# Two reordered steps in the attention layer of a two-layer streaming encoder: half projections of the first two frame tiles, and the first scores one group ahead of their values

## The chip, the cores and the metric

The kernel runs on one Trainium2 chip, on all 8 of its NeuronCores. Every core runs the same program on its own 1024 new frames (plus a halo of 192 earlier ones) and on 2 of the 16 running streams; no core talks to another. The metric is the device time of the slowest core in microseconds (us). A core has a matmul engine (TensorE, PE in the profile; its weight loads are PEld), VectorE (DVE), ScalarE (ACT), GpSimd (POOL) and SyncE (SP), each with its own instruction stream, and 16 DMA engines that all queues share. The engines wait for each other through semaphores only.

## What is computed

```python
# layer 0: sliding-window attention (window = 3 chunks of 64 frames), layer 1: Conformer convolution
h = x @ w_in;  q, k, v, g = split(h)             # 2048 -> 2048 + 512 + 512 + 2048
q, k = partial_rope(q), partial_rope(k)
s = (q . k) * 64**-0.5                           # masked to chunks c-2, c-1, c
p = exp(s) / (sum(exp(s)) + exp(sink))
y = ((p @ v) * silu(g)) @ w_out
x = layer_norm(alpha * x + y)
# layer 1
a, b, g = split(x @ w_in1);  u = a * sigmoid(b)
c = layer_norm(depthwise_conv31(u) + bias)
x = layer_norm(alpha * x + (silu(c) * silu(g)) @ w_out1)
```

The outputs are the encoded frames and the newest keys, values and convolution rows for the next step.

## The kernel before

A core holds 1280 slots of frames, 10 tiles of 128. The attention layer's input projection (stage A) goes through ten blocks of 512 weight columns: block 0 is K, block 1 is V, blocks 2 to 5 are Q, blocks 6 to 9 are the gate. Three weight buffers `Wc` rotate. A block of weights is 2 MB of bf16 and comes in two transfers, k rows 0 to 7 (semaphore `wa_ld`) and 8 to 15 (`wb_ld`).

One list, made by `stage_a()`, orders stage A for all engines: each engine walks the same list and issues its part of each entry. The entries are:

- `("x", p)`: TensorE transposes frame tile p (16 transposes of 128 x 128 into the one PSUM tile `psT`); ScalarE (even p) or VectorE (odd p) copies `psT` to `B1`. The next transposes wait for that copy.
- `("tok", ...)`: TensorE projects one frame tile on one block, 16 matmuls of 512 columns into `psA`; ScalarE takes it out of PSUM; for K and Q, VectorE rotates it and GpSimd casts it.
- `("half", ...)`: the first 8 of the 16 matmuls of such a tile; the `tok` entry with `halved` set then issues only the other 8. The list before uses this in the Q blocks only.
- `("flush", ...)`: transposes of two rotated tiles, and VectorE's copies.
- `("score", k)` and `("value", k)`: attention group k of 76 (a pair of heads of 64 new frames, or of a running stream). The score is 4 matmuls; ScalarE takes their exponentials in 4 instructions; the value is 8 matmuls on them, two of which are the denominators; VectorE (or, for every second group in the Q blocks, ScalarE) inverts these, and VectorE multiplies.
- `("gate", ...)`: one gate projection, 16 matmuls of 368 columns.

`attend()` is called once in each place for attention work, behind a `tok`, `half` or `gate`. Before, its first call issues score 0, score 1 and value 0 in a row; each later call issues score k+1 and value k. On TensorE a score waits for the exponentials of the score before it (three `pS` banks), a value for its own exponentials.

At the start GpSimd issues the transfers in this order, and the queue serves them in it: frame tile 0, block 0 first half, frame tile 1, block 0 second half, frame tiles 2 to 6, then tiles 7, 8 and 9 (each once an earlier tile is transposed), and blocks 1 and 2. TensorE's list begins x 0, tok 0, x 1, x 2, tok 1, x 3, tok 2.

In `group()` (the matmuls of L613) only the first tile of a block waits for the block's transfers:

```python
            if first and k0 == 0:
                pe.wait_ge(wa_ld[blk % 3], 16 * (blk // 3 + 1))
            if c >= 2 and k0 == 0:
                pe.wait_ge(*FREE[c - 2])
            for kk in range(k0, k1):
                if first and kk == 8:
                    pe.wait_ge(wb_ld[blk % 3], 16 * (blk // 3 + 1))
```

Behind stage A follow the output projection with its layer norm, the convolution layer's projections with the depthwise convolution (545 to 1000 us), and its output projection with the last layer norm.

Of the kernel before, what the change touches and what calls it, by code (L numbers as in the profile page):

```python
# [50 lines left out]
def attn_items():  # L51

    items = []
    for jj in range(4):
        for j in range(2, 19):
            if j % 2 == 0:
                i1, i2 = j // 2 - 1, j // 2
            else:
                i1, i2 = (j - 1) // 2, (j - 3) // 2
            items.append(("p", i1, i2, j, jj, 64, 64 * j - 128))  # L60
        for b in range(2):
            items.append(("s", b, 9, 19 + b, jj, 16, 1024 + 64 + 32 * b))
    return items


def stage_a():

    ev, pending, done, settled = [], [], {}, {}
    num = {"c": 0, "t": 0, "r": 0, "f": 0, "e": 0, "m": 0, "ns": 0, "nv": 0}
    items = attn_items()

    def flush(n):
        batch = pending[:n]
        ev.append(("flush", num["f"], num["e"], batch))
        num["f"] += 1  # L80
        for entry in batch:
            num["e"] += 1
            done[entry[:3]] = num["e"]
        del pending[:n]

    def start(kind, j, i):
        ev.append(("half", num["c"], kind, j, i))

    def tok(kind, j, i, halved=False):
        ev.append(("tok", num["c"], num["t"], kind, j, i, num["r"], halved))  # L90
        num["c"] += 1
        num["t"] += 1
        if kind != "v":
            pending.append((kind, j, i, num["r"]))
            num["r"] += 1
            if len(pending) == 3:
                flush(2)

    def gate(j, g, c0, n):
        ev.append(("gate", num["c"], num["m"], j, g, c0, n))  # L100
        num["c"] += 1
        num["m"] += 1

    def ready(k):
        kind, _, _, j, jj, _, _ = items[k]
        return k < len(items) and ("q", jj, j // 2 if kind == "p" else 9) in settled

    def score():
        ev.append(("score", num["ns"]))
        num["ns"] += 1  # L110

    def attend(queries):
        k = num["nv"]
        if k == len(items) or not ready(k):
            return
        if num["ns"] == k:
            score()
        if num["ns"] == k + 1 < len(items) and ready(k + 1):
            score()
        ev.append(("value", k, queries and k % 2 == 1))  # L120
        num["nv"] += 1

    ev.append(("x", 0))
    for i in range(10):
        if i == 1:
            ev.append(("x", 1))
        if 1 <= i < 9:
            ev.append(("x", i + 1))
        tok("k", 0, i)
    ev.append(("end", 0))  # L130
    for i in range(10):
        tok("v", 0, i)
        if i == 1:
            flush(2)
        if i == 8:
            pending.extend([("c", 0, 0, 0), ("c", 0, 1, 0)])
            flush(2)
    ev.append(("end", 1))
    for j in range(4):
        for i in range(1, 10):  # L140
            settled.update(done)
            double = j >= 1 and i % 3 == 0
            if double:
                start("q", j, i)
                attend(True)
            tok("q", j, i, double)
            attend(True)
        ev.append(("end", 2 + j))
    for j in range(4):
        order = [(g, b) for g in range(4) for b in GATE_BLOCKS]  # L150
        if j == 3:
            order = [(g, b) for b in GATE_BLOCKS for g in range(4)]
        for g, (c0, n) in order:
            settled.update(done)
            gate(j, g, c0, n)
            if pending:
                flush(min(2, len(pending)))
            attend(False)
        assert num["nv"] >= min(19 * (j + 2), len(items))
        ev.append(("end", 6 + j))  # L160
    assert num["nv"] == len(items)
    return ev, done


def build_nc():
    nc = bass.Bass("TRN2", target_bir_lowering=False)
    pe, act, dve, pool, sp = nc.tensor, nc.scalar, nc.vector, nc.gpsimd, nc.sync
# [222 lines left out]
    def sem(name):  # L390
        return nc.alloc_semaphore(name=name)
# [23 lines left out]
    xT_pe, xT_act, xT_dve = sem("xT_pe"), sem("xT_act"), sem("xT_dve")  # L415
# [24 lines left out]
    ut_pe, ut_act = sem("ut_pe"), sem("ut_act")  # L440

    EV, EVAC = stage_a()
    ITEMS = attn_items()
    NI = len(ITEMS)
# [157 lines left out]
    def tensor_engine():  # L602
        pe.wait_ge(const_dve, 1)
        def group(c, blk, lhsT, rhs, cols=512, k0=0, k1=16):
            first = c in (0, AFTER[0], AFTER[1], AFTER[2], AFTER[3], AFTER[4], AFTER[5], AFTER[6], AFTER[7], AFTER[8])
# [7 lines that stand above are left out]
                ins = pe.matmul(psA[c % 2][:, 0:cols], lhsT=lhsT(kk), rhs=rhs(kk), start=(kk == 0), stop=(kk == 15))  # L613
            if k1 == 16:
                ins.then_inc(proj_pe, 1)
# [40 lines left out]
        for ev in EV:  # L656
            if ev[0] == "x":
                p = ev[1]
                pe.wait_ge(xb_ld[p % NX], 16 * (p // NX + 1))
                if p >= 1:  # L660
                    pe.wait_ge(*((xT_act, p // 2 + 1) if p % 2 else (xT_dve, p // 2)))
                for kk in range(16):
                    ins = pe.transpose(out=psT[:, kk * 128:(kk + 1) * 128],
                                       in_=xb16[p % NX][:, kk * 128:(kk + 1) * 128], identity=identb[:])
                ins.then_inc(xT_pe, 1)
            elif ev[0] == "half":
                _, c, kind, j, i = ev
                group(c, blk, lambda kk: B1[:, kk, i * 128:(i + 1) * 128], lambda kk: Wc[blk % 3][:, kk, :], k1=8)
            elif ev[0] == "tok":
                _, c, t, kind, j, i, r, halved = ev  # L670
                if kind == "k":
                    pe.wait_ge(*((xT_dve, i // 2 + 1) if i % 2 else (xT_act, i // 2 + 1)))
                group(c, blk, lambda kk: B1[:, kk, i * 128:(i + 1) * 128], lambda kk: Wc[blk % 3][:, kk, :],
                      k0=8 if halved else 0)
            elif ev[0] == "gate":
                _, c, m, j, g, c0, n = ev
                group(c, blk, lambda kk: Wc[blk % 3][:, kk, g * 128:(g + 1) * 128], lambda kk: B1[:, kk, c0:c0 + n], n)
            elif ev[0] == "flush":
                _, f, e, batch = ev
                if e >= 1:  # L680
                    pe.wait_ge(qT_dve, e)
                for s, (kind, j, i, r) in enumerate(batch):
                    if kind == "c":
                        pe.wait_ge(ck_ld[i], 16)
                    else:
                        pe.wait_ge(q16_pool, r + 1)
                    src = ck16[i] if kind == "c" else t16[r % 4]
                    for q in range(4):
                        ins = pe.transpose(out=psQ[:, s * 512 + q * 128:s * 512 + (q + 1) * 128],  # L689
                                           in_=src[:, q * 128:(q + 1) * 128], identity=identb[:])  # L690
                ins.then_inc(qT_pe, 1)
            elif ev[0] == "score":
                scores(ev[1])
            elif ev[0] == "value":
                values(ev[1])
            else:
                blk += 1
# [713 lines left out]

    sync_engine()
    tensor_engine()
    scalar_engine()
    vector_engine()
# [119 lines left out]
```

## Time and profile before

| | |
|---|---|
| median of 3 runs | 1180.26 us (1178.85 to 1182.1) |
| the profiled execution, its own time | 1178.53 us |
| its span on the slowest core (core 4) | 1177.5 us |
| spans of the 8 cores | 1170.9 to 1177.5 us |
| TensorE matmul busy | 1104.4 us (94%) |
| VectorE, ScalarE, GpSimd busy | 594.1, 437.4, 348.6 us |
| stage A, opening (0 to 35 us): TensorE busy | 13.2 us of 35 |
| stage A, 130 to 440 us: TensorE busy | 307.6 us of 310 |

The share of busy time says which engine carries the kernel; the timeline of that engine says where it stood still and what ended each wait (the name behind the arrow). The tables of windows also have the granted clock of TensorE, 1.00 for 2.4 GHz and 0.50 for 1.2 GHz.

### The profile page before, as it was taken

What the parts mean: (1) busy time and instruction counts of PE and PEld (TensorE: products, weight loads), DVE (VectorE), ACT (ScalarE), POOL (GpSimd) and SP (SyncE); (2) the same over time, 40 slices, a digit from 0 to 9 for tenths busy, and PEclk for the clock granted to TensorE, in tenths of its full rate; (3) what the DMA queues carried; (4) which work ended last, traced back from release to release, by engine and by line L of the source; (5) the groups of instructions that cost most, each with busy time, mean ns of one, the idle gap of its engine ahead of it and who ended that gap; (6) DMA issues with size and microseconds to landing.
All of it is one profiled execution on the core that took longest, in us unless ns stands there. A gap on an engine that the chain in (4) does not pass through costs nothing.

```text
span 1177.5 us, 20707 instructions; the slowest of 8 cores (1170.9 to 1177.5 us)
## 1 busy us (share of the span) xinstructions
PE 1104.4 (94%) x7112; PEld 624.3 (53%) x7168; DVE 594.1 (50%) x1119; ACT 437.4 (37%) x918; POOL 348.6 (30%) x315
## 2 busy tenths in 40 slices
PE   3999999999999999999999999999999999469996
PEld 1554444445555554444566666666666666324442
DVE  0421566766878626777402332322222236379996
ACT  1221455666555311222312222222222224357773
POOL 2221111122233330000004443333334446116565
PEclk8999999999999999999999999999999999879998
DMA  9995452284754386335356998776666775962333
GB/s 146 163 161 94 61 73 37 38 114 66 109 73 65 98 166 130 143 143 150 104 77 93 155 131 121 113 115 97 94 99 104 103 115 104 156 201 107 117 116 143
DMA packets 103153, 132.40 MB, mean 112 GB/s; under 512 B 5294, under 2 KB 92078, under 8 KB 97998
## 3 DMA queue, kind: packets, MB, share of 16 engines
q0 software_dynamic: 66448, 69.54, 44.8%
q1 hardware_dynamic: 36604, 61.54, 17.4%
q8 instruction: 60, 0.98, 0.3%
q14 instruction: 41, 0.34, 0.1%
HBM read 172.03 MB, written 29.70 MB: 171 GB/s over the span
## 4 chain that ended last, share of the span: by engine, by line
PE 83%; DVE 6%; issue 4%; DMA 4%; ACT 1%; DVEq 0%; POOL 0%; SPq 0%; ACTq 0%; POOLq 0%
PE psA L613 27%; PE pC L725 10%; PE pa L742 10%; PE pb L742 10%; PE pg L742 10%; PE pc L754 5%; PE pE L829 2%; PE pS L631 2%; DMA cs<-cst 2%; DMA W<-wina 2%; PE pOD L649 2%; DVE x32e L1025 2%; DVE zt L1231 1%; PE psQ L689 1%; DVE x32e L1035 1%
## 5 line engine op out<-in xcount | busy, mean ns | idle before, releaser
L613 PE MATMUL psA<-W,B 128*128 128x512 bf16 x866 | 203.2, 386 | 13.3 <-DMA W<-wina 10.5
L613 PEld LDWEIGHTS psA<-W,B 128*128 128x128 bf16 x896 | 84.7, 99 | 115.0 <-issue 24.5
L1341 POOL TENSOR_TENSOR E<-cmask,wpolys 128x1152 bf16<-128x1152 bf16 x64 | 133.8, 2121 | 3.0 <-PE pc L754 2.7
L742 PE MATMUL pa<-x1T,cw 128*128 128x368 bf16 (+1 forms) x768 | 127.5, 319 | 0.3 <-issue 0.3
L742 PE MATMUL pb<-x1T,cw 128*128 128x368 bf16 (+1 forms) x768 | 125.8, 316 | 0.0
L613 PE MATMUL psA<-B,W 128*128 128x368 bf16 x768 | 125.8, 319 | 0.0
L742 PE MATMUL pg<-x1T,cw 128*128 128x368 bf16 (+1 forms) x768 | 125.5, 316 | 0.0
L829 PE MATMUL pE<-Wk,G 128*128 128x512 bf16 x438 | 97.0, 379 | 3.4 <-DVE x32e L1025 2.7
L742 PEld LDWEIGHTS pa<-x1T,cw 128*128 128x128 bf16 x768 | 75.2, 98 | 43.5 <-issue 0.4
L742 PEld LDWEIGHTS pb<-x1T,cw 128*128 128x128 bf16 x768 | 74.7, 97 | 42.3
L613 PEld LDWEIGHTS psA<-B,W 128*128 128x128 bf16 x768 | 72.3, 98 | 46.8 <-issue 6.1
L742 PEld LDWEIGHTS pg<-x1T,cw 128*128 128x128 bf16 x768 | 74.7, 97 | 41.5
L1133 DVE RECIPROCAL rD<-Dsb 128x256 f32<-128x256 f32 (+1 forms) x55 | 89.2, 1622 | 9.7 <-DVE Dsb L1122 9.6
L1169 DVE SCALAR_TENSOR_TENSOR S<-pc,consts_sb,S 128x280 f32<-128x280 f32 x64 | 32.5, 509 | 114.5 <-ACT sq L937 114.1
L922 ACT ACTIVATE sig<-pb 128x368 f32<-128x368 f32 (+1 forms) x48 | 22.7, 472 | 168.0 <-PE pb L742 168.0
L754 PE MATMUL pc<-Up,E 128*128 128x280 bf16 x576 | 79.1, 282 | 3.1 <-DVE S L1169 2.9
L1300 POOL CAST t<-t 128x512 bf16<-128x512 f32 x46 | 28.3, 614 | 179.1 <-DVE t L1094 179.1
L1155 DVE SCALAR_TENSOR_TENSOR Ust<-sig,pa 128x368 bf16<-128x368 f32 x32 | 17.2, 538 | 122.3 <-ACT sig L922 122.3
L829 PEld LDWEIGHTS pE<-Wk,G 128*128 128x128 bf16 x448 | 43.4, 98 | 57.3 <-issue 5.9
L1171 DVE TENSOR_TENSOR S<-S,sq 128x280 f32<-128x280 f32 x64 | 73.5, 1148 | 0.0
L1306 POOL TENSOR_TENSOR B<-tg,B 128x368 bf16<-128x368 f32 x48 | 42.3, 882 | 102.7 <-DVE tg L1111 102.7
L874 ACT ACTIVATE P<-pS,consts_sb 128x256 bf16<-128x256 f32 (+1 forms) x152 | 70.6, 464 | 0.0
(152 smaller groups left out, 1489.3 us busy)
## 6 DMA issues: line engine op xcount, KB each, us to landing
cw<-cwin POOLq DMA_DIRECT2D x16, 1536.0 KB, 18.2
W<-wina POOLq DMA_DIRECT2D x20, 1024.0 KB, 15.7
x32c<-xcat SPq DMA_DIRECT2D x9, 1024.0 KB, 5.0
x1s<-x32c SPq DMA_DIRECT2D x9, 1024.0 KB, 4.0
x32e<-x1s SPq DMA_DIRECT2D x8, 1024.0 KB, 5.8
y_p<-x32e SPq DMA_DIRECT2D x8, 1024.0 KB, 4.0
xb<-xcat POOLq DMA_DIRECT2D x10, 512.0 KB, 25.0
us<-Ust SPq DMA_DIRECT2D x64, 72.0 KB, 8.3
```

Of the source, the lines that this page charges most:

```text
L613: ins = pe.matmul(psA[c % 2][:, 0:cols], lhsT=lhsT(kk), rhs=rhs(kk), start=(kk == 0), stop=(kk == 15))
L725: ins = pe.matmul(pC[(g + 2) % 6][0:m, :], lhsT=B2[:, kk, c0:c0 + m], rhs=W[:, kk, :], start=(kk == 0), stop=(kk == 15))
L742: ins = pe.matmul(phases(p[it % 2], n), lhsT=cw[ct % 2][:, kk, col * 128:(col + 1) * 128], rhs=x1T[:, kk, :, t0:t0 + n], start=(kk == 0), ...
L754: ins = pe.matmul(pc[k % 2][:, 0:NC], lhsT=E4[k % NE][:, 4 * (8 - j):4 * (8 - j) + 4, :], rhs=Up[ct % 3][:, b, j:j + NC], start=(j == 0), ...
L829: ins = pe.matmul(pE[cg][0:m, :], lhsT=h_tile(kk), rhs=Wk[kk][:, cg * 512:(cg + 1) * 512], start=(kk == 0), stop=(kk == 15))
L874: act.activation(out=P2[k % 2][:, h * n4:(h + 1) * n4], in_=pS[u % 3][:, 256:256 + n4], func=AF.Exp, bias=kmB[:, bcol:bcol + 1], scale=0.1 ...
L1133: dve.reciprocal(out=rD[:, 0:n4], in_=Dsb[:, 0:n4]).then_inc(rcp_dve, 1)
L1169: dve.scalar_tensor_tensor(out=S1[:], in0=pc[k % 2][:, 0:NC], scalar=bpoly[:, k:k + 1], in1=S1[:], op0=OP.add, op1=OP.add).then_inc(s1_dve, 1)
L1171: dve.tensor_tensor(out=S2[:], in0=S2[:], in1=sq[k % 2][:], op=OP.add).then_inc(s2_dve, 1)
L1300: pool.tensor_copy(out=t16[r % 4][:], in_=t32[r % 2][:]).then_inc(q16_pool, 1)
L1306: pool.tensor_tensor(out=att, in0=tg[m % 2][:, 0:n], in1=att, op=OP.mult).then_inc(gated_pool, 1)
L1341: pool.tensor_tensor(out=E4[k % NE][:], in0=cmask[:].unsqueeze(1).broadcast_to([128, 36, 32]), in1=wpoly[:, k, :].unsqueeze(2).broadcast_t ...
```

## The change

It alters the order list and one wait. In the list, x 0 is followed by the first half of tile 0, then x 1 and the first half of tile 1; the second half of tile 0 follows, then x 2, the second half of tile 1, x 3, and all goes on as before. On TensorE the half entry of the K block gets the wait for the copy of its tile, which only the tok entry had. In `attend()` the first call issues score 0 alone; each later call issues score k+1 and value k as before, so that every value comes one call later, and the last value has a call of its own. The number of instructions of each kind stays the same.

```diff
@@ stage_a(), attend() and the first entries
-        if num["ns"] == k:
+        if num["ns"] == 0:
             score()
+            return
         if num["ns"] == k + 1 < len(items) and ready(k + 1):
             score()
         ev.append(("value", k, queries and k % 2 == 1))
         num["nv"] += 1
 
-    ev.append(("x", 0))
+    for i in range(2):
+        ev.append(("x", i))
+        ev.append(("half", i, "k", 0, i))
     for i in range(10):
-        if i == 1:
-            ev.append(("x", 1))
         if 1 <= i < 9:
             ev.append(("x", i + 1))
-        tok("k", 0, i)
+        tok("k", 0, i, i < 2)
@@ tensor_engine()
             elif ev[0] == "half":
                 _, c, kind, j, i = ev
+                if kind == "k":
+                    pe.wait_ge(*((xT_dve, 1) if i % 2 else (xT_act, 1)))
                 group(c, blk, lambda kk: B1[:, kk, i * 128:(i + 1) * 128], lambda kk: Wc[blk % 3][:, kk, :], k1=8)
```

TensorE's order at the start, before (`psT<-identb,xb` are transposes of a frame tile, `psA<-W,B` the projection, `psQ` a flush):

```order
L663 MATMUL psT<-identb,xb_0_69 128x128 x16
L613 MATMUL psA<-W_45,B_43 128x512 x16
L663 MATMUL psT<-identb,xb_1_70 128x128 x16
L663 MATMUL psT<-identb,xb_2_71 128x128 x16
L613 MATMUL psA<-W_45,B_43 128x512 x16
L663 MATMUL psT<-identb,xb_3_72 128x128 x16
```

The same stretch of TensorE with the change (its lines stand one further down, at L664 and L614):

```order
L664 MATMUL psT<-identb,xb_0_69 128x128 x16
L614 MATMUL psA<-W_45,B_43 128x512 x8
L664 MATMUL psT<-identb,xb_1_70 128x128 x16
L614 MATMUL psA<-W_45,B_43 128x512 x16
L664 MATMUL psT<-identb,xb_2_71 128x128 x16
L614 MATMUL psA<-W_45,B_43 128x512 x8
L664 MATMUL psT<-identb,xb_3_72 128x128 x16
```

The 16 in the middle are 8 of tile 1 (first half of the weights) and 8 of tile 0 (second half): tile 1's transposes and 8 of its matmuls have moved ahead of the first matmul that needs the weights' second half.

TensorE at the first attention group, before (`psQ` is the flush that makes its queries ready, `pS` scores, `pOD` values):

```order
L689 MATMUL psQ<-identb,t_3_66 128x128 x4
L613 MATMUL psA<-W_47,B_43 128x512 x16
L631 MATMUL pS<-B_44,KT 128x256 x8
L649 MATMUL pOD<-P_0_78,V 64x256
L650 MATMUL pOD<-P_0_79,V 64x256
```

And with the change:

```order
L692 MATMUL psQ<-identb,t_3_66 128x128 x4
L614 MATMUL psA<-W_47,B_43 128x512 x16
L632 MATMUL pS<-B_44,KT 128x256 x4
L614 MATMUL psA<-W_47,B_43 128x512 x16
L692 MATMUL psQ<-identb,t_0_63 128x128 x4
L692 MATMUL psQ<-identb,t_1_64 128x128 x4
L632 MATMUL pS<-B_44,KT 128x256 x4
L650 MATMUL pOD<-P_0_78,V 64x256
L651 MATMUL pOD<-P_0_79,V 64x256
```

Eight score matmuls in a row have become four, a whole projection and a flush, and four; the first value stands behind these.

## Rows read from the trace of the kernel before

**Rows 1.** The page, busy us (share of the span) xinstructions of each engine.
```profile
PE 1104.4 (94%) x7112; PEld 624.3 (53%) x7168; DVE 594.1 (50%) x1119; ACT 437.4 (37%) x918; POOL 348.6 (30%) x315
```
**Rows 2.** Waits of TensorE, whole span: us in total, times, longest.
```profile
PE psA L613 <- DMA W<-wina: 10.5, 2, 5.8
...
PE pE L819 <- DMA Wk<-cwout: 9.9, 1, 9.9
```
**Rows 3.** Timeline of core 4, opening: start us, us, engine, line [idle before].
```profile
9.41 1.86 PE L663 MATMUL psT<-identb,xb 128*128 128x128 bf16 x16 [9.41 <-DMA xb<-xcat]
...
15.96 3.57 PE L613 MATMUL psA<-W,B 128*128 128x512 bf16 x8 [4.69 <-DMA W<-wina]
...
25.32 3.57 PE L613 MATMUL psA<-W,B 128*128 128x512 bf16 x8 [5.79 <-DMA W<-wina]
...
28.69 1.61 PE L663 MATMUL psT<-identb,xb 128*128 128x128 bf16 x16
...
32.13 1.05 PE L663 MATMUL psT<-identb,xb 128*128 128x128 bf16 x16 [1.84 <-DVE B L1069]
...
33.28 1.88 ACT L844 ACTIVATE B<-psT 128x2048 bf16<-128x2048 bf16 x1 [3.70 <-PE psT L663]
...
36.48 1.06 PE L663 MATMUL psT<-identb,xb 128*128 128x128 bf16 x16
```
**Rows 4.** Windows of core 4: busy of each engine, then granted clock, DMA share, GB/s.
```profile
30.00:31.00 1.00, 0.29 (x6) 0.12 (x3) 0.90 (x6) 0.00 (x0) 0.17 (x1) 1.00 0.94 143
...
126.00:127.00 1.00, 1.00 (x4) 0.30 (x2) 1.00 (x1) 0.00 (x0) 0.00 (x0) 0.50 1.18 119
```
**Rows 5.** Issues of frame tiles (timeline), then us to landing: tile 1, 2, pair 2+3.
```profile
3.21 0.57 POOL L1276 DMA_DIRECT2D xb<-xcat  x1
...
4.62 2.72 POOL L1276 DMA_DIRECT2D xb<-xcat  x5
...
xb<-xcat POOLq DMA_DIRECT2D x1, 512.0 KB, 15.7
...
xb<-xcat POOLq DMA_DIRECT2D x1, 512.0 KB, 23.6
...
xb<-xcat POOLq DMA_DIRECT2D x2, 512.0 KB, 25.0
```
**Rows 6.** Blocks 1 and 2: issues, landing of block 1's second half, TensorE there.
```profile
34.25 3.53 POOL L1262 DMA_DIRECT2D W<-wina  x4
...
W<-wina POOLq DMA_DIRECT2D x1, 1024.0 KB, 29.8
...
68.90 10.31 PE L613 MATMUL psA<-W,B 128*128 128x512 bf16 x47
```
**Rows 7.** Timeline of TensorE, core 4, first attention groups and a later tile.
```profile
121.92 0.61 PE L631 MATMUL pS<-B,KT 64*128 64x256 bf16 x6
...
123.67 0.38 PE L631 MATMUL pS<-B,KT 64*128 64x256 bf16 x2 [1.14 <-ACT P L874]
...
124.61 0.31 PE L649 MATMUL pOD<-P,V 128*64 128x256 bf16 x2 [0.57 <-ACT P L874]
...
125.19 5.31 PE L613 MATMUL psA<-W,B 128*128 128x512 bf16 x16
...
136.23 3.63 PE L613 MATMUL psA<-W,B 128*128 128x512 bf16 x16
```
**Rows 8.** Timeline of TensorE, core 1: its second K tile.
```profile
33.85 5.12 PE L613 MATMUL psA<-W,B 128*128 128x512 bf16 x16
```
**Rows 9.** Waits of TensorE, core 4, 130 to 440 us: all of them.
```profile
PE psA L613 <- issue: 1.9, 12, 0.2
```
**Rows 10.** Timeline of core 4, a half entry in a Q block and the next call.
```profile
252.96 0.48 ACT L874 ACTIVATE P<-pS,consts_sb 128x256 bf16<-128x256 f32 x1
...
254.01 0.31 PE L649 MATMUL pOD<-P,V 128*64 128x256 bf16 x2
...
257.29 0.42 ACT L884 ACTIVATE rD<-rD 128x256 f32<-128x256 f32 x1
```

## The prediction

> **What bounds the kernel now.** I read the busy table first: TensorE is busy 1104.4 us of a span of 1177.5 us, the next engine 594.1 [rows 1]. So the other engines matter only where TensorE waits for them, and the table of TensorE's waits comes second. Its largest entry in stage A is the weights' transfer, 10.5 us in two waits [rows 2]. The timeline of the opening shows both [rows 3]: 8 matmuls run from 15.96 us, when the first half of block 0 is there; then TensorE stands 5.79 us until the second half lets the next 8 start at 25.32. After them come tile 1's transposes (28.69), a wait of 1.84 for VectorE's copy, tile 2's transposes (32.13), the projection of tile 1 and tile 3's transposes (36.48). From there on TensorE has no wait up to the first attention group, where two stand in a row, both for exponentials: 1.14 us before the fourth score pair and 0.57 before the first value [rows 7]. Behind it, from 130 to 440 us, its only idle time is 1.9 us in 12 pieces of 0.16 that no engine ends [rows 9]. So stage A is TensorE's own stream with two holes, and the change goes at both.
>
> **The change, part 1: the opening.** Nothing is added on any engine and no transfer is moved in the queue; TensorE's order alone differs. I follow it on core 4.
> - Half of tile 0: starts at 15.96 as before. These 8 take 3.37 us up to the next instruction (25.32 to 28.69, the same 8 at the same pace) [rows 3], so tile 1's transposes can start at 19.3. Their data are there: issued 3.21, landed 15.7 later, 18.9 [rows 5].
> - Half of tile 1 waits for VectorE's copy. Before, 3.44 us lay between the start of tile 1's transposes and the first instruction behind the copy (28.69 to 32.13) [rows 3]; the same here gives 22.8. Its 8 matmuls take 3.37 us at that pace and 1.75 at the pace of 47 such in 10.31 us [rows 6]: it ends between 24.5 and 26.2.
> - Second half of tile 0: not before 25.3. At the fast pace it ends at 27.0 to 27.9.
> - Tile 2's transposes need their frames: issued 4.62, landed 23.6 later, 28.2 [rows 5]. They take 1.06, so they end at 29.3, and ScalarE's copy, which took 1.88 [rows 3], ends at about 31.3. The second half of tile 1 runs under it, to 31.0.
> - Tile 3's transposes need that copy (31.3) and their frames. The five tiles were issued 0.54 us apart, and the pair of tiles 2 and 3 has a median of 25.0, so tile 3 took 26.4: 5.16 + 26.4 = 31.6 [rows 5].
>
> So tile 3 starts at **31.6** where it started at 36.48: **4.9 us** earlier. This is also the upper bound, since the queue does not run faster than before. The lower bound: if every matmul and transpose up to there runs at the slow pace, half of tile 1 ends at 26.2, the second half of tile 0 at 29.6, tile 2's transposes (1.86 [rows 3]) at 31.5, the second half of tile 1 at 34.8: 1.7 us earlier. I take 4.9, because on core 4 the pace had doubled before 5 us of unbroken work were over (25.32 to 30.0, granted clock 1.00 in the window from 30 [rows 4]), and here TensorE works without a break from 15.96 to 21.
>
> What is late next? From tile 3 on a tile takes 4.35 us of TensorE or more (32.13 to 36.48) [rows 3] and a frame transfer 3.4 (28.2 to 31.6), so TensorE falls behind the queue again. Block 1's second half was issued as the second of the four in 34.25 + 3.53, at 35.15, and landed 29.8 later, at 65.0; it is needed 24 matmuls into the row at 68.90, at 74.1 [rows 6]. With the gain that is 69.2: 4.2 us to spare. GpSimd's issues for blocks 1 and 2 hang on tile 2's transposes and move ahead with them; its casts, queued behind those issues, end before 36 us, when the flush wants them. I cost these at nothing. The reordering of VectorE's list (copy of tile 1 before rotation of tile 0) costs nothing either: that rotation is wanted by the flush only, behind tile 2's projection.
>
> The Trainium skill says, in "TensorE: Matmul & The Clock Gate", section "Part 4: PE-mode transpose", that the full clock does not engage for transposes. This trace disagrees: 16 transposes took 1.86 us at 9.41 and 1.05 at 32.13 [rows 3]. By that rule tile 2's would end at 30.1, the copy at 32.1, tile 3 would start at 32.1, and the sum below would be 0.5 us smaller.
>
> **Part 2: the first attention group.** Score 0 now stands alone, and a projection with a flush (4 us) lies between it and score 1, another score away from value 0. Before, the exponentials of score 0 were all done by 124.61, 2.7 us after the score began at 121.92 [rows 7]; 4 us now cover them, and both waits go, 1.14 + 0.57 = **1.7 us** [rows 7]. Behind these waits the next projection took 5.31 us where 16 such matmuls take 3.63 [rows 7], and the granted clock read 0.50 in that stretch [rows 4]: another **1.7 us** on core 4. I expect it to go, since nothing makes TensorE pause there any more; the low bound is that it stays, or comes elsewhere. Cores 2, 4 and 6 pay these 1.7 us here; cores 0, 1, 3 and 5 pay them in the opening instead (core 1: 5.12 us for its second tile [rows 8]), behind the wait for VectorE's copy. So nearly every core has one such dip, and both waits that precede one are cut.
>
> The later calls: every value moves one call down, and score k+1 still stands ahead of value k in the same call, so a value has as long for its exponentials as before. What shifts is which value falls to ScalarE: the odd ones, now in the calls behind a half entry, the shortest. There the slack is smallest: the fourth exponential ended at 252.96 + 0.48 = 253.44 and the value began at 254.01 [rows 10], 0.57 us. ScalarE adds two instructions of 0.42 [rows 10] there, but after the exponentials in its order. The bounds are nothing and 0.84 - 0.57 = 0.3 us in each of 9 half entries, 2.4 us; I take nothing, as no wait for ScalarE stands in this stretch at all [rows 9]. The last value moves one gate down; the gate products that need it come two gates later.
>
> **Sum.** 4.9 + 1.7 + 1.7 = 8.3 us. Against the profiled execution that is 1178.53 - 8.3 = 1170.2; the median of the runs lies 1.7 above this execution, so the forecast is 1180.26 - 8.3 = **1171.9 us**. All that follows hangs on TensorE's progress, the late transfers too: the output weights for which it waits 9.9 us [rows 2] are issued once TensorE has finished the last gate projection. So I let the whole gain through.
>
> **The rivals.**
> - *A dip in the opening.* The changed opening has short waits of its own: 1.6 us for the copy, about 1 each for the weights and tile 2, under 1 for tile 3. Cores 0, 1, 3 and 5 lost their clock behind the single wait for the copy. If the slowest core dips at tile 2 or 3, it loses 1.7 again: 6.6 gained, 1173.6. For it: four of eight cores did. Against: there is more matmul work between the waits than before. 0.20.
> - *The opening stays slow or the frames land later* (they share memory with seven cores that now work differently): the lower bound of 1.7 instead of 4.9, with part 2 in full: 5.1, so 1175.1. 0.09.
> - *The opening's gain is given back* to something that does not move with TensorE, a transfer above all: block 1 or a later one. Then part 2's 3.4 are left, 1176.9, which is no change that can be measured. Against it: 4.2 us to spare at block 1, and later blocks are issued by TensorE's progress. 0.12.
> - *Slower: the shifted values starve.* Place: the 33 calls in the Q blocks. Price: the 0.57 us wait for exponentials that now shows once [rows 7], in each of them: 33 x 0.57 = 18.8, less 8.3, so 10.5 slower, 1190.8. It decides from 0.25 us a call (8.3 / 33). Against it: the distance from score to value has not shrunk, and the stretch has no such wait [rows 9]. 0.05.
> - That the change doesn't do what it says can be left out: the order of instructions shows both moves.
>
> **How the numbers follow.** The forecast has 0.54. A measurement of this kernel can tell about 0.3%, 3.5 us, from no change: faster means below 1176.7. The forecast and the first two rivals lie there, 0.83, and a little of the third: 0.84. The rest of the third is within 0.3%: 0.11. Slower: 0.05. The range reaches from the forecast less the spread of the medians (the three runs lie 3.3 apart) to the third rival: 1169 to 1177. It leaves out the slower rival, and some on either side.
>
> **What would show it.** In the opening: half of tile 0 at 16, transposes of tile 1 at 19.3, half of tile 1 near 23, second half of tile 0 at 25.3, tile 3 near 31.6. The wait for weights should read 4.7 + about 1 instead of 10.5. Near 115 us, one score alone, no wait for exponentials, and all projections of Q at 3.6 us. From 130 to 440 us still no wait for ScalarE or VectorE. It is wrong if tile 3 starts at 34 or later, if one core shows a projection of 5 us in the first 40 us, or if a value waits for exponentials behind a half entry.

## The result and the profile after

The changed kernel takes **1171.56 us** (median of 6 runs, 1170.42 to 1173.5), the kernel before 1179.22 in the same comparison (6 runs, 1178.85 to 1182.1). The ratio is **0.9935**, 95% interval 0.9925 to 0.9945: 7.7 us less. Executions in which cores of one die ran longer at a lower granted clock (in the comparisons below up to 1383 us in all) are left out of every ratio.

The slowest core of the profiled execution is now core 2 (span 1172.5). To compare like with like I read core 4 again, whose span went from 1177.5 to 1169.9. First the busy table of the page, of core 2. It answers to [rows 1] and hardly differs, since the change moves work and waits and adds nothing:

```profile
PE 1105.3 (94%) x7111; PEld 624.3 (53%) x7168; DVE 595.4 (51%) x1120; ACT 436.2 (37%) x916; POOL 348.6 (30%) x315
```

Some waits of TensorE on core 4 (us in total, times, longest):

```profile
PE psT L664 <- DMA xb<-xcat: 11.6, 3, 9.4
...
PE psA L614 <- DMA W<-wina: 5.7, 2, 5.0
...
PE psA L614 <- DVE B L1072: 1.5, 1, 1.5
```

The wait for weights fell from 10.5 [rows 2] to 5.7. What is left of it is the first half's 4.95 and 0.75 for the second. New are 2.2 us for frame tiles 2 and 3 (11.6 less the first tile's 9.4) and 1.5 for VectorE's copy, which cost 1.8 before. No wait for exponentials is in the table any more. The timeline of core 4's opening answers to [rows 3]:

```profile
16.18 3.57 PE L614 MATMUL psA<-W,B 128*128 128x512 bf16 x8 [4.95 <-DMA W<-wina]
19.55 1.91 PE L664 MATMUL psT<-identb,xb 128*128 128x128 bf16 x16
...
22.94 1.89 PE L614 MATMUL psA<-W,B 128*128 128x512 bf16 x8 [1.48 <-DVE B L1072]
25.58 1.89 PE L614 MATMUL psA<-W,B 128*128 128x512 bf16 x7 [0.75 <-DMA W<-wina]
...
28.94 1.05 PE L664 MATMUL psT<-identb,xb 128*128 128x128 bf16 x16 [1.48 <-DMA xb<-xcat]
...
30.09 1.88 ACT L847 ACTIVATE B<-psT 128x2048 bf16<-128x2048 bf16 x1 [1.94 <-PE psT L664]
...
32.44 1.05 PE L664 MATMUL psT<-identb,xb 128*128 128x128 bf16 x16 [0.71 <-DMA xb<-xcat]
```

The two idle pieces of 5.79 and 1.84 us [rows 3] have become four of 1.48, 0.75, 1.48 and 0.71, and the second half of tile 0 runs in 1.89 us where it took 3.57. Tile 3's transposes start at 32.44 instead of 36.48. The landings of tile 2, and of tiles 2 and 3 together, from issues at 4.62 and 5.16 as in [rows 5], were a little later than before:

```profile
xb<-xcat POOLq DMA_DIRECT2D x1, 512.0 KB, 24.1
...
xb<-xcat POOLq DMA_DIRECT2D x2, 512.0 KB, 25.6
```

So tile 3 took 2 x 25.6 - 24.1 = 27.1 us and landed at 32.3, 0.7 us later than in the first trace. The first attention groups, against [rows 7]:

```profile
117.88 0.39 PE L632 MATMUL pS<-B,KT 64*128 64x256 bf16 x4
118.21 3.63 PE L614 MATMUL psA<-W,B 128*128 128x512 bf16 x16
...
122.22 0.40 PE L632 MATMUL pS<-B,KT 64*128 64x256 bf16 x4
122.54 0.31 PE L650 MATMUL pOD<-P,V 128*64 128x256 bf16 x2
```

The score stands alone, no piece of idle time is left, and the projection behind it takes 3.63 us, on this core and on all others.

Where the time went can be followed by milestones. The table is made from the timelines of all eight cores of each profiled execution (the experiments' rows are used below). A *dip* is a row of matmuls at the 1.2 GHz level behind a pause. In the opening it is counted where a core takes over 1 us longer from tile 2's transposes to tile 3's than the cores at the full pace; the second half of tile 0, slow behind the long wait for weights on every core of before, is not counted. At the attention group it is a tile of over 3.9 us where 3.6 is usual. "Third place" is at 575 to 590 us, explained under the last experiment.

| us, mean of 8 cores | tile 3 starts | first score to output projection | output projection starts | cores with a dip: opening, attention, third place |
|---|---|---|---|---|
| before | 37.97 | 312.76 | 436.18 | 4, 3, 5 |
| before, second trace | 37.13 | 312.97 | 435.56 | 2, 4, 6 |
| the change | 32.61 | 310.44 | 428.49 | 0, 0, 7 |
| opening alone | 31.87 | 313.17 | 430.48 | 0, 5, 6 |
| attention alone | 37.84 | 310.42 | 433.71 | 5, 0, 5 |
| last tile early | 32.18 | 310.22 | 427.84 | 0, 0, 0 |

At the output projection the change is 7.7 us ahead of the first trace of before and 7.1 ahead of the second; the median of the runs says 7.7. That the gain is passed on to the end is read from these medians. The profiled executions alone don't show it to the last microsecond: from the output projection to the end of its span a core takes 738.6 and 737.7 us in the two traces of before and 740.2 with the change, on average, and this execution of the change was its slowest of six (1173.5). From core to core the last 80 us vary by several us.

### The profile page after: what moved, and what is told of

Its sections match the earlier page's. It is cut to its first block, busy times and chain, and to the rows that moved or that the text cites. A ratio compares the mean times of both kernels' runs of the same rounds, so it can differ in the third digit from the quotient of the medians.

```text
span 1172.5 us, 20706 instructions; the slowest of 8 cores (1165.3 to 1172.5 us)
## 1 busy us (share of the span) xinstructions
PE 1105.3 (94%) x7111; PEld 624.3 (53%) x7168; DVE 595.4 (51%) x1120; ACT 436.2 (37%) x916; POOL 348.6 (30%) x315
## 4 chain that ended last, share of the span: by engine, by line
PE 78%; DMA 9%; DVE 6%; issue 4%; ACT 1%; POOL 0%; DVEq 0%; SPq 0%; ACTq 0%; POOLq 0%
PE psA L614 24%; PE pC L728 10%; PE pa L745 10%; PE pg L745 9%; PE pb L745 9%; PE pc L757 5%; DMA W<-waout 3%; PE pE L832 2%; DMA cw<-cwin 2%; DMA xb<-xcat 2%; PE pS L632 2%; DMA cs<-cst 2%; DVE x32e L1028 2%; PE pOD L650 2%; DVE zt L1234 1%
## 5 line engine op out<-in xcount | busy, mean ns | idle before, releaser
L614 PE MATMUL psA<-W,B 128*128 128x512 bf16 x865 | 200.2, 382 | 10.6 <-DMA W<-wina 6.4
L614 PEld LDWEIGHTS psA<-W,B 128*128 128x128 bf16 x896 | 83.9, 98 | 109.7 <-issue 17.7
L614 PE MATMUL psA<-B,W 128*128 128x368 bf16 x768 | 126.0, 320 | 0.0
L614 PEld LDWEIGHTS psA<-B,W 128*128 128x128 bf16 x768 | 72.2, 98 | 46.9 <-issue 6.3
## 6 DMA issues: line engine op xcount, KB each, us to landing
xb<-xcat POOLq DMA_DIRECT2D x10, 512.0 KB, 27.1
```

## The experiments

Ratios are to the kernel before, measured beside each kernel; its own median moved between 1176.85 and 1180.14, so ratios are compared, not times.

**1. The opening alone.** The changed kernel with the first attention call of before:

```diff
-        if num["ns"] == 0:
-            score()
-            return
+        if num["ns"] == k:
+            score()
```

> The opening of the change alone; the first attention call is that of before. Theory (the two parts add up, each by what its own waits cost): tile 3's transposes start near 32.4 us on core 4 as with the whole change, 4.0 us earlier than before; the two waits for exponentials (1.1 and 0.6 us) are back; time about 1179.2 - 4.0 to 5 = 1174.5 to 1175. On cores 0, 1, 3 and 5, which lost their clock in the opening before, tile 3 starts 6 us earlier, because no projection of 5 us stands there any more. Rival (each core pays one dip of the clock somewhere, and the dip only moves): the cores that paid in the opening before now pay at the first attention group, a projection of 5.3 us behind the waits on all or nearly all cores, and the pure gain is 4 us on every core. If instead cores 0, 1, 3, 5 have neither dip, the dips are separate. Second rival (the opening's gain is given back later): output projection's first matmul starts less than 3 us earlier than before on every core.

Measured: 1171.9 us beside 1177.95, ratio 0.9952 (0.9939 to 0.9964), 5.7 us less, somewhat more than the 4 to 5 expected. Tile 3 starts at 31.87 on average, and no core has a dip in the opening. At the attention group cores 0, 1, 2, 3 and 7 have one (4.79 to 5.31 us), cores 4, 5 and 6 none. The rival that each core pays exactly one dip somewhere falls: three cores pay in neither place. That the gain is given back falls too: the output projection starts 5.7 us earlier than in the first trace of before, 5.1 earlier than in the second.

**2. The attention part alone.** The kernel before, with the three lines of the first call taken from the change.

> The attention part of the change alone; the opening is that of before. Theory: both waits for exponentials are gone (1.7 us on every core), and so is the projection of 5.3 us on the cores that had it there (2, 4, 6). Cores 0, 1, 3, 5 still pay 1.5 to 1.9 us in the opening, so the slowest core gains about 1.7 to 3.4: time 1176 to 1177.5. Together with the opening alone the gains add up to the 7.7 of the whole change within 1.5 us. Rival (the shift of all later values costs something that the opening's gain hides): a gain under 1 us, and waits of TensorE for ScalarE or VectorE between 130 and 440 us.

Measured: 1175.14 us beside 1177.95, ratio 0.9979 (0.997 to 0.9988), 2.5 us less. From first score to output projection a core takes 310.33 to 310.65 us, as with the whole change; before, 312.07 or 312.08 without a dip. That is 1.4 to 1.7 us on every core. Five cores dip in the opening. No wait for ScalarE or VectorE from 130 to 440 us: the shift of the later values has no price that shows. The two ratios give 0.9952 x 0.9979 = 0.9931 for both, against 0.9935 measured: the parts add up.

**3. The kernel before, once more.**

> The kernel before, unchanged, for a second trace: which cores lose their clock in the opening and which at the first attention group. Theory (where the dip falls is a matter of phase): a different set of cores than in the first trace, and still a projection of 4.5 to 5.3 us in one of the two places on most cores. Rival (it belongs to the core): the same cores 0, 1, 3, 5 in the opening and 2, 4, 6 at the attention group.

1178.89 us. In this trace cores 6 and 7 dip in the opening, and cores 0, 5, 6 and 7 at the attention group; cores 1 to 4 nowhere up to there. A dip belongs neither to a core nor once to each: cores 6 and 7 pay twice, four cores not at all. Their opening took 12.3 us from the weights' second half to tile 3, where cores without a dip take 11.16.

What tells the cores apart in the opening does stand in the traces. In the first trace of before, tile 2's transposes on core 5, then on core 7:

```profile
32.89 1.87 PE L663 MATMUL psT<-identb,xb 128*128 128x128 bf16 x16 [2.35 <-DVE B L1069]
```

```profile
32.27 1.05 PE L663 MATMUL psT<-identb,xb 128*128 128x128 bf16 x16 [1.53 <-DVE B L1069]
```

Four traces have this opening (both of before, experiments 2 and 7), 32 cores in all. On the 12 that dip the wait for VectorE's copy was 2.01 to 2.35 us, on the 20 others 1.53 to 1.90. The wait was long where tile 1's transposes, just before it, had taken 1.06 to 1.44 us, and short where they had taken 1.55 to 1.91: a core whose clock had already risen there stood longer for the same copy, and lost the clock again. These are the figures of this opening and not a limit for others: at the third place cores waited the same 1.93 us with and without a dip.

**4. Only tile 1's transposes moved.**

```diff
-    for i in range(2):
-        ev.append(("x", i))
-        ev.append(("half", i, "k", 0, i))
+    ev.append(("x", 0))
+    ev.append(("half", 0, "k", 0, 0))
+    ev.append(("x", 1))
...
-        tok("k", 0, i, i < 2)
+        tok("k", 0, i, i < 1)
```

> The attention part as in the change; in the opening only tile 1's transposes move ahead of the second half of the weights, its first 8 matmuls stay behind tile 2's transposes with the other 8. Theory (what the opening gains is bounded by the landing of tiles 2 and 3 and the copy between them, so the moved half is worth little): second half of tile 0 at 25.5, tile 2's transposes at 28.9, tile 1's projection 29.8 to 33.3, tile 3's transposes at 33.3, 0.9 us later than with the whole change; so of the opening's 4.0 us the transposes bring 3.1. Rival (the half projection carries the gain, 8 matmuls of full value): tile 3 at 34.2 or later.

Its one comparable run took 1172.03 us, too few for a ratio; the reading goes by the trace. The timeline of TensorE on core 1:

```profile
20.02 1.29 PE L664 MATMUL psT<-identb,xb 128*128 128x128 bf16 x16
25.67 3.57 PE L614 MATMUL psA<-W,B 128*128 128x512 bf16 x8 [4.35 <-DMA W<-wina]
29.04 1.88 PE L664 MATMUL psT<-identb,xb 128*128 128x128 bf16 x16
30.74 3.62 PE L614 MATMUL psA<-W,B 128*128 128x512 bf16 x16
34.20 1.06 PE L664 MATMUL psT<-identb,xb 128*128 128x128 bf16 x16
```

Without the moved half a pause of 4.35 us is left, and behind it both the second half of tile 0 (3.57 where the change has 1.89) and tile 2's transposes (1.88 where it has 1.05) run at half the pace. The second half of tile 0 takes 3.4 to 3.6 us on all eight cores. Measured from the start of tile 0's second half to tile 3, the mean of the eight cores is 8.4 us; the change has 6.4, before has 11.16 without a dip. I had expected tile 3 only 0.9 us later; it is 1.2 later by the mean start, and 1.9 by this stretch. Neither of my two numbers was right: what I had left out is the clock behind the pause.

**5. Tile 2's frames ahead of the weights' second half,** with tile 2's transposes in the gap:

```diff
+    ev.append(("x", 2))
     for i in range(10):
-        if 1 <= i < 9:
+        if 2 <= i < 9:
             ev.append(("x", i + 1))
@@ gpsimd_engine()
         load_xb(1)
+        load_xb(2)
         load_wa(0, 1)
-        for p in range(2, NX):
+        for p in range(3, NX):
```

> The whole change, and GpSimd issues tile 2's frames ahead of the second half of block 0's weights; TensorE transposes tile 2 behind the half of tile 1, then come both second halves, then tile 3. Theory (tile 3's start is bounded by its own landing and by TensorE's work behind the weights): weights land at 28.7, the second halves run 28.8 to 32.2, tile 3's transposes start at 32.2 instead of 32.4, since its frames land near 31.9 in either order; time the same as with the change within 1 us. Rival (the waits that are left, 1.5 for tile 2 and 0.7 for tile 3, are what the order costs, and go with it): tile 3 starts 1.5 to 2 us earlier, near 30.5.

1172.02 us, ratio 0.9937 (0.9924 to 0.9949): the time is the change's, but not for the reason given. TensorE's timeline on core 4, then the granted clock in one window (the figure before DMA share and GB/s):

```profile
25.67 1.06 PE L665 MATMUL psT<-identb,xb 128*128 128x128 bf16 x16
29.91 4.72 PE L615 MATMUL psA<-W,B 128*128 128x512 bf16 x15 [3.19 <-DMA W<-wina]
34.47 1.06 PE L665 MATMUL psT<-identb,xb 128*128 128x128 bf16 x16
```

```profile
30.00:31.00 1.00, 1.00 (x3) 0.35 (x3) 0.00 (x0) 0.00 (x0) 1.00 (x2) 0.50 1.16 172
```

On all eight cores the two second halves behind the pause of 2.1 to 4.4 us took 4.7 to 6.4 us instead of 3.6, and tile 3 started at 34.0 to 36.3, not at 32.2. Both theories missed. The output projection starts 2.1 us later than with the change. The whole time is nevertheless the same: in this profiled execution one core dips in the third place, with the change seven do. What the rest is was not looked into; the last 80 us vary by several us from core to core.

**6. The other parity of ScalarE's divisions,** `k % 2 == 0` for `k % 2 == 1` in `attend()`:

> The whole change, but ScalarE divides the even attention groups of the Q blocks instead of the odd ones, which puts its divisions back behind the same calls as before the change. Theory (the shift costs nothing): TensorE waits for neither ScalarE nor VectorE between 130 and 440 us, the output projection starts within 0.3 us of the change's, time the same within 1 us. Rival (divisions behind the half entries cost a little): the output projection starts 1 to 2 us earlier than with the change.

1171.67 us, ratio 0.9936 (0.9923 to 0.995). From first score to output projection 310.21 us on average against 310.44: the shift as such costs at most 0.2 us.

The opening here is that of the change, and one core shows what the prediction's first rival feared. Core 3 waited 1.99 us for tile 2's frames, and the second half of tile 1 behind its transposes ran at half the pace:

```profile
30.02 1.05 PE L664 MATMUL psT<-identb,xb 128*128 128x128 bf16 x16 [1.99 <-DMA xb<-xcat]
30.91 3.56 PE L614 MATMUL psA<-W,B 128*128 128x512 bf16 x8
```

Its tile 3 started at 34.27, where the other seven cores have 31.7 to 33.0. It is one core of 32 in the four traces with this opening (the change, experiments 1, 6 and 10); on the 31 others no pause behind the first half of tile 0 was longer than 1.86 us.

**7. The pauses at the attention group filled.** To the kernel before are added matmuls whose results nobody reads:

```diff
+        def fill(n):
+            for kk in range(n):
+                pe.matmul(pOD[1][:], lhsT=B1[:, kk, 0:128], rhs=B1[:, kk, 0:512], start=True, stop=True)
@@ scores()
+                if u == 3:
+                    fill(5)
                 if u >= 3:
                     pe.wait_ge(P_act, u - 2)
@@ values()
+            if k == 0:
+                fill(2)
             pe.wait_ge(P_act, 2 * k + 2)
```

> The kernel before, with seven matmuls of 512 columns whose results nobody reads: five in the first wait for exponentials (1.14 us) and two in the second (0.57 us). Both pauses are then full of work of the same length. Theory (the long projection behind them is the clock, lost through the pauses): on no core a projection over 3.7 us behind the first group, and from the first score to the output projection 312.1 us on all eight cores, against 312.1 on cores without and 314.0 with the dip before. So the waits and the clock are separate prices, 1.7 us each. Rival (the dip comes from the small score and value matmuls or from the transposes, not from the pause): half of the cores still show 4.8 to 5.3 us there.

TensorE on core 4:

```profile
122.04 1.25 PE L619 MATMUL pOD<-B 128*128 128x512 bf16 x5
123.25 0.38 PE L637 MATMUL pS<-B,KT 64*128 64x256 bf16 x2
123.56 0.60 PE L619 MATMUL pOD<-B 128*128 128x512 bf16 x2
...
124.77 3.63 PE L613 MATMUL psA<-W,B 128*128 128x512 bf16 x16
```

The exponentials come no sooner, the time in the group is the same, and no core dips behind it: 312.07 to 312.29 us to the output projection on all eight. In the two traces of before seven of sixteen cores dipped here, in experiment 1 five of eight. The small score and value matmuls are still there, so they are not the cause. It is one run (1176.04 us beside 1176.85), so the saving shows in the trace and not in the time. The wait and the clock are two prices, and the second goes without touching the first.

**8. The pause of the fifth experiment filled:** ten such matmuls behind tile 2's transposes.

> Tile 2's frames ahead of the weights' second half, as in the run before, with ten matmuls of 512 columns that nobody reads behind tile 2's transposes, 2.2 us in a pause of 3.2 to 4.2 us. Theory (the pause alone turned the two second halves slow): the 16 matmuls behind the weights take 3.6 us instead of 4.7 to 6.4 on every core, and tile 3 starts 4.4 us after them in any case, near 32.4. Rival (something else slows them, as the copy or the transfers): they stay over 4.5 us.

On six cores the 16 matmuls take 3.61 us; on cores 2 and 7 they take 5.30. Core 2, then core 0:

```profile
23.99 2.32 PE L621 MATMUL pOD<-W,B 128*128 128x512 bf16 x10
28.31 5.30 PE L615 MATMUL psA<-W,B 128*128 128x512 bf16 x16 [2.00 <-DMA W<-wina]
33.44 1.06 PE L671 MATMUL psT<-identb,xb 128*128 128x128 bf16 x16
```

```profile
26.44 2.11 PE L621 MATMUL pOD<-W,B 128*128 128x512 bf16 x9
29.07 3.61 PE L615 MATMUL psA<-W,B 128*128 128x512 bf16 x16 [0.52 <-DMA W<-wina]
```

On core 2 the weights came later behind the added work, and 2.00 us of pause were left; core 7 had 2.21. The six cores that kept the clock had 0.52 to 1.89 left. So the pause did it, but little separates the two cases: 1.89 us on core 1 cost nothing and 2.00 on core 2 cost 1.7. The theory, 3.6 us on every core, held on six. Tile 3 starts at 32.63 on average, no sooner than with the change (32.61), and at 32.2 on the six cores without a dip, as in experiment 10 with the order of the change (32.18): no worth of the order of the two transfers shows. The one run took 1170.38 us.

**9. Experiment 4 with its pause filled.** Behind the wait for tile 1's copy stand eight matmuls that nobody reads, in the place of the moved half:

```diff
                 ins.then_inc(xT_pe, 1)
+                if p == 1:
+                    pe.wait_ge(xT_dve, 1)
+                    fill(8)
```

> Only tile 1's transposes moved, as before, but behind the copy of tile 1 come eight matmuls of the same size as the half projection that the change puts there; nobody reads them, and tile 1's projection stays whole. Measured from the start of the second half of tile 0 to tile 3's transposes: before 11.2 us on core 4, transposes moved 8.0 to 8.9, the whole change 6.9. Theory (the moved half works twice: it keeps the clock, and it takes 8 matmuls from the row behind): the second half of tile 0 runs in 1.9 us instead of 3.6, and the stretch is 7.6 to 7.9. Rival (the clock has no part in it): it stays at 8.0 to 8.9.

Core 4:

```profile
22.05 1.89 PE L620 MATMUL pOD<-W,B 128*128 128x512 bf16 x8 [1.48 <-DVE B L1081]
24.75 1.89 PE L614 MATMUL psA<-W,B 128*128 128x512 bf16 x8 [0.81 <-DMA W<-wina]
```

The second half of tile 0 runs in 1.89 us on all eight cores, and the stretch to tile 3 is 7.2 to 8.3 us, 7.7 on average. So the opening's gain splits as follows, in that stretch: 11.16 before; 8.4 with the transposes moved (2.8 less); 7.7 with the clock kept (0.7 less); 6.4 with the half doing real work (1.2 less). The one run took 1170.88 us.

**10. A third pause of the same kind.** In the convolution layer's first channel block every core waits 1.93 us for ScalarE's copy of the last frame tile. With the change, cores 4 and 5:

```profile
578.14 0.91 PE L773 MATMUL pT<-identb,st 64*128 64x64 bf16 x16 [1.93 <-ACT x1T L911]
578.99 3.88 PE L745 MATMUL pa<-x1T,cw 128*128 128x352 bf16 x16
```

```profile
578.46 0.62 PE L773 MATMUL pT<-identb,st 64*128 64x64 bf16 x16 [1.93 <-ACT x1T L911]
579.01 2.56 PE L745 MATMUL pa<-x1T,cw 128*128 128x352 bf16 x16
```

The projection behind it takes 2.56 us on core 5 and 3.88 on core 4, and more than 3.8 on seven of eight cores. This kernel moves the transposes and the copy, on top of experiment 6:

```diff
@@ tensor_engine()
-                if ct == 0 and part == "a" and r == 2:
+                if ct == 0 and part == "g" and r == 1:
                     x1_transposes(8)
+                if ct == 0 and part == "a" and r == 2:
                     pe.wait_ge(x1T_act, 9)
@@ scalar_engine()
+                    if ct == 0 and r == 1:
+                        x1_evac(8)
                     gate(ct, r)
                     if ct == 0 and r == 0:
                         x1_cast(8)
-                    if ct == 0 and r == 1:
-                        x1_evac(8)
```

> The whole change with ScalarE's divisions as in the run with the other parity, and one more pause cut by the same means: in the convolution layer's first channel block, the transposes of the last frame tile move ahead of the second gate projection, and ScalarE's copy of them ahead of its silu, so that the copy (1.93 us of waiting on every core) lies under 2.5 us of matmuls. Theory (a pause costs its length and, on the cores where the clock falls behind it, 1.7 us more): from the output projection to the last layer's statistics 564.9 us on all cores, against 566.8 without and 568.5 with a dip; the slowest core gains 2 to 3.6 us over the change, time 1168 to 1169.5. Rival (the tail behind, where TensorE waits 20 us for weights and GpSimd, takes it back): the stretch is shorter, the time the same within 0.5.

```profile
571.78 1.05 PE L711 MATMUL pT<-identb,x1b 128*128 128x128 bf16 x16
572.68 2.66 PE L745 MATMUL pg<-x1T,cw 128*128 128x368 bf16 x16
575.26 0.64 PE L774 MATMUL pT<-identb,st 64*128 64x64 bf16 x16
575.84 2.56 PE L745 MATMUL pa<-x1T,cw 128*128 128x352 bf16 x16
```

Above is core 4. The pause is gone, no core dips, and from the output projection to the last layer's statistics all eight cores take 564.7 to 564.9 us (with the change 567.0 to 569.2). **1165.81 us** beside 1176.85, ratio **0.9903** (0.9887 to 0.992). This version beats both kernels: 11.4 us under before in ratio, 3.8 under the change, where 2 to 3.6 were expected. The tail took nothing back.

## Why the prediction was right, and where it was off

- *Two holes in TensorE's own stream, and the rest hangs on it:* shown by experiments 1 and 2, whose gains add up, and by the milestones.
- *The opening, 4.9 us:* measured 4.0 on core 4. The mis-sized step is tile 3's start. I took one trace's landing (31.6) as fixed; in the second the frames came at 32.3. Why is not known; no run shows that the other cores' transfers delay them. On the other cores ScalarE's copy of tile 2 ended last, 0.4 us of wait. The mean over the cores is nevertheless 5.4 us, above what I called the upper bound, since four of them lost 1.5 to 1.7 there before. The half of tile 1 started at 22.94, as predicted near 22.8, and the second half of tile 0 ran at the full pace, as I had taken it to. My reason for it, that TensorE works without a break from 15.96 to 21, is not enough: in experiment 4 core 1 works without a break from 16.66 to 21.3, and behind the pause of 4.35 us that follows, the second half runs at half the pace. It is fast only because the moved half stands in the pause (experiments 4 and 9). I had counted the half as work done early; it is also what keeps the clock.
- *The two waits for exponentials, 1.7 us:* measured 1.7 on core 4 and 1.4 to 1.7 over the cores, with the change and in experiment 2.
- *The dip at the attention group, 1.7 us on core 4:* measured 1.7 there (5.31 to 3.63). But the sentence that nearly every core has one such dip was wrong: it fitted the first trace only. In the second, four cores have none and two have two (experiment 3). That a pause was its cause, which I had argued, is now shown by experiment 7.
- *The shifted values, nothing:* at most 0.2 us.
- *The sum of 8.3:* measured 7.4 on core 4 at the output projection (4.0 + 1.7 + 1.7), 7.7 in the median of the runs. The forecast of 1171.9 lies 0.3 from the measured median, and that closeness is partly luck: it started from 1180.26, the median of three runs of before. From 1179.22, that of six, the same 8.3 us would have given 1170.9, 0.6 too low, as the sum is too large by the same 0.6.
- *Downstream nothing is given back:* nothing shows that it is: the medians lie 7.7 us apart, the starts of the output projection 7.1 to 7.7. The prediction did not see the third pause, where the changed kernel's profiled execution dipped on seven cores and before on five and six. One or two cores more at 1.5 to 1.7 us are 0.2 to 0.4 us in the mean.
- *The first rival, a dip in the changed opening* (chance 0.20): on none of the eight cores of the change's own trace, on one core in experiment 6.
- *Transposes and the clock:* the Trainium skill's statement in "TensorE: Matmul & The Clock Gate", "Part 4: PE-mode transpose", disagrees with the trace again: tile 2's 16 transposes took 1.05 us, and 1.88 in experiment 4 behind the longer pause. Their time changes with the clock as that of the projections does.
- One slip in the description of the kernel above: the denominators are four of a value's eight matmuls, not two. No number rests on it.

Left open: where the 0.2 us between the two parities lie; why the waits of 1.14 and 0.57 us at the attention group, the same on every core, cost the clock on about half of them; and why seven cores dip in the third place with the change and one in experiment 5, other than by chance. In the opening the length of the wait tells the cores apart; in the two other places these traces don't show what does.

## What to carry to other kernels

A pause of TensorE has two prices: its length, and the matmuls behind it at half the pace, here mostly 1.1 to 1.7 us behind pauses of 1.7 to 2.4 us, in about half of the cases. So read every wait together with the length of the row behind it, and on several cores and more than one trace. To move small work into a pause, choose what splits it (a projection's half whose operands are there) rather than what stands at its start; real work pays twice, here 0.7 us for the clock and 1.2 for the work (experiments 9 and 4). Several short pauses cost less than one long one did, but in the changed opening one core of 32 still dipped. The filling matmuls are a test and no cure for the wait itself, which keeps its length. Look for all pauses of a kind: the third one here was as large as the second, and lay where nobody had looked.

## What the runs showed of the hardware that I had not expected

The clock fell to its low level behind pauses of 2.1 to 4.4 us on eight of eight cores (experiment 5, with 0.50 read on core 4), behind the waits of 1.14 + 0.57 us at the attention group on seven of sixteen cores of before, and behind 1.93 us with some small transposes on eleven of sixteen. Filling the same time with matmuls brought it to none of eight (experiment 7), and the two cores of experiment 8 that dipped still had 2.00 and 2.21 us of pause left. It is not the length of one pause alone: core 6 of experiment 9 kept the clock behind 2.04 us, and core 5 of experiment 5 ran the half of tile 1 in 3.20 us instead of 1.89 behind waits of 0.41 and 1.48 us with 16 transposes between them. The same instructions of the same kernel thus took 3.63 or 5.31 us, from core to core and from run to run.

In the first 20 us the granted clock of the profile is no guide: on core 4 of before it reads 1.00 from 16 to 19 us, where 8 matmuls of 512 columns take 3.57 us, the same as from 25.32, where it reads 0.50.
